# RWKV chunk products, inversion and products with the inverse as 64x64 blocks instead of masked 128x128 tiles

## What was changed

The masked 128x128 tiles become pairs of 64x64 blocks. The first block of a pair (the first chunk) lies in partitions 0 to 63, the second in partitions 64 to 127, and both use the same 64 columns. Every 128x128 product of the inversion becomes two 64x64 products, one on each half of the partitions. The pair products and the products with the inverse are made per head and chunk in the same way. The elementwise instructions of the inversion keep their number and go from 128x512 to 128x256 elements. In the first stage the masking goes from two 128x256 instructions for each unit to one 128x512 instruction for every two units, and ACT gets eight copies that gather the triangular factor. In the scan two operands are read from another layout; the products there stay the same. The new function has a last part for a caller that passes `join`; nothing here does, and it is cut below.

```diff
@@ -1497,12 +1497,11 @@
             rwkv_prepare(nc, T, A, h, hp, lora, tm, kr, bk, bonus, gate, end_decay, par, slots, gate_w)
             y = one.enter_context(sbuf(nc, "y", [P, S]))
             with ExitStack() as solve:
-                ltrb = solve.enter_context(sbuf(nc, "lt_rb", [P, UNITS, 2, P]))
-                akrk = solve.enter_context(sbuf(nc, "ak_rk", [P, UNITS, 2, P]))
+                pairs = solve.enter_context(sbuf(nc, "chunk_pairs", [P, UNITS, 2, 2, CH]))
                 wt = solve.enter_context(sbuf(nc, "w_turned", [P, NT, P]))
                 u = solve.enter_context(sbuf(nc, "u", [P, NT, P]))
-                rwkv_solve(nc, T, kr, bk, tm, ltrb, akrk, wt, u)
-                rwkv_scan(nc, T, kr, tm, ltrb, akrk, wt, u, end_decay, y)
+                rwkv_solve(nc, T, kr, bk, tm, pairs, wt, u)
+                rwkv_scan(nc, T, kr, tm, pairs, wt, u, end_decay, y)
             rwkv_finish(nc, T, A, h, hp, y, bonus, gate, ln_w, ln_b, out, slots, gate_w)
 
 
@@ -1727,95 +1726,105 @@
                 copy_out(dve, nc.vector.tensor_copy, 1)
 
 
-def rwkv_solve(nc, T, kr, bk, tm, ltrb, akrk, wt, u):
-    def lane(uu):
-        return uu % NT, slice((uu // NT) * RD, (uu // NT + 1) * RD)
+def rwkv_solve(nc, T, kr, bk, tm, pairs, wt, u):
+    CHUNKS = [slice(0, CH), slice(CH, P)]
 
     with ExitStack() as tmp:
-        inv = tmp.enter_context(sbuf(nc, "inv", [P, UNITS, P]))
-        inv_t = tmp.enter_context(sbuf(nc, "inv_t", [P, UNITS, P]))
-        xs = tmp.enter_context(sbuf(nc, "x_join", [P, UNITS, P]))
-        lm = tmp.enter_context(sbuf(nc, "l_join", [P, UNITS, P]))
-        ident4 = T.ident[:, :].rearrange("p (o n) -> p o n", o=1).to_broadcast([P, 4, P])
-        def level_mask(k):
-            return T.join_mask[:, k:k + 1, :].to_broadcast([P, 4, P])
-        with stage(nc, "pair_made", "low_made", "pair_used", "masked", "low_masked", "low_used", "inv_made", "inv_t_part", "inv_t_made") as (
-                block, pair_made, low_made, pair_used, masked, low_masked, low_used, inv_made, inv_t_part, inv_t_made):
+        lt = tmp.enter_context(sbuf(nc, "lt_halves", [P, UNITS, CH]))
+        inv = tmp.enter_context(sbuf(nc, "inv", [P, UNITS, CH]))
+        inv_t = tmp.enter_context(sbuf(nc, "inv_t", [P, UNITS, CH]))
+        xs = tmp.enter_context(sbuf(nc, "x_join", [P, UNITS, CH]))
+        lm = tmp.enter_context(sbuf(nc, "l_join", [P, UNITS, CH]))
+        groups = [(4 * g, 4, 0) for g in range(GROUPS)]
+        with stage(nc, "pair_made", "low_made", "masked", "low_masked", "lt_kept", "inv_made", "inv_t_part", "inv_t_made") as (
+                block, pair_made, low_made, masked, low_masked, lt_kept, inv_made, inv_t_part, inv_t_made):
+            steps = [(g, e) for g in range(NT // 2) for e in range(2)]
             @block.tensor
             def _(pe):
-                for uu in range(UNITS):
...
-                        mm.then_inc(low_made, 1)
+                for g in range(NT // 2):
+                    if g >= 2:
+                        pe.wait_ge(masked, 2 * (g - 1))
+                    for t in (2 * g, 2 * g + 1):
+                        for c, rows in enumerate(CHUNKS):
+                            toks = slice(t * P + c * CH, t * P + (c + 1) * CH)
+                            for e, ch in enumerate(CHUNKS):
+                                for kind in range(2):
+                                    at = ((t % 2) * 2 + kind) * P
+                                    last = nc.tensor.matmul(T.ps[2 * (g % 2) + e][rows, at:at + P], bk[ch, kind, toks], kr[ch, t, :, rows],
+                                                            start=True, stop=True)
+                                low = nc.tensor.matmul(T.ps[4 + e][rows, t * CH:(t + 1) * CH], kr[ch, t, 0, rows], bk[ch, 0, toks],
+                                                       start=True, stop=True)
+                    low.then_inc(pair_made, 1)
 
             @block.vector
             def _(dve):
-                for uu in range(UNITS):
...
-                                                ALU.mult).then_inc(low_masked, 1)
+                for i, (g, e) in enumerate(steps):
+                    dve.wait_ge(pair_made, g + 1)
+                    u0 = e * NT + 2 * g
+                    nc.vector.tensor_tensor(pairs[:, u0:u0 + 2, :, :, :].rearrange("p u k a n -> p (u k) (a n)"),
+                                            T.ps[2 * (g % 2) + e][:, :].rearrange("p (q n) -> p q n", q=4),
+                                            T.half_pair.to_broadcast([P, 4, P]), ALU.mult).then_inc(masked, 1)
+                for e in range(2):
+                    nc.vector.tensor_tensor(inv[:, e * NT:(e + 1) * NT, :], T.ps[4 + e][:, :].rearrange("p (q n) -> p q n", q=NT),
+                                            T.half_low.to_broadcast([P, NT, CH]), ALU.mult).then_inc(low_masked, 1)
+            @block.scalar
+            def _(act):
+                for i, (g, e) in enumerate(steps):
+                    act.wait_ge(masked, i + 1)
+                    u0 = e * NT + 2 * g
+                    nc.scalar.activation(lt[:, u0:u0 + 2, :], pairs[:, u0:u0 + 2, 0, 0, :], ACT.Copy).then_inc(lt_kept, 1)
 
             @block.gpsimd
             def _(pool):
-                for g in range(GROUPS):
...
-        av = xs
+                ident = T.half_ident
+                for i, (g, e) in enumerate(steps):
+                    us = slice(e * NT + 2 * g, e * NT + 2 * g + 2)
+                    pool.wait_ge(masked, i + 1)
+                    nc.gpsimd.tensor_tensor(inv_t[:, us, :], pairs[:, us, 0, 0, :], T.half_joins[:, 0:1, :].to_broadcast([P, 2, CH]), ALU.mult
+                                            ).then_inc(inv_t_part, 1)
+                    pool.wait_ge(inv_t_part, i + 1)
+                    nc.gpsimd.tensor_tensor(inv_t[:, us, :], ident.to_broadcast([P, 2, CH]), inv_t[:, us, :], ALU.subtract
+                                            ).then_inc(inv_t_made, 1)
+                for e in range(2):
+                    us = slice(e * NT, (e + 1) * NT)
+                    pool.wait_ge(low_masked, e + 1)
+                    nc.gpsimd.tensor_tensor(inv[:, us, :], ident.to_broadcast([P, NT, CH]), inv[:, us, :], ALU.subtract).then_inc(inv_made, 1)
+        invert_halves(nc, T, lt, inv, inv_t, xs, lm, groups, range(1, 6), lambda k, d: T.half_joins[:, k:k + 1, :])
+        av = xs[:, :, :].rearrange("p (t e) n -> p t (e n)", e=2)
         with stage(nc, "av_made", "av_kept", "u_made", "u_kept", "w_made", "w_kept") as (
                 block, av_made, av_kept, u_made, u_kept, w_made, w_kept):
+            heads = CHUNKS
             @block.tensor
             def _(pe):
-                by_tile = [(t, e * NT + t, slice(e * RD, (e + 1) * RD)) for t in range(NT) for e in range(2)]
-                for i, (t, uu, ch) in enumerate(by_tile):
-                    mm = nc.tensor.matmul(T.ps[t // 4][:, (t % 4) * P + ch.start:(t % 4) * P + ch.stop], akrk[:, uu, 0, :],
-                                          tm[:, 1, t, ch], start=True, stop=True)
-                    if i % 8 == 7:
+                for t in range(NT):
+                    for e, ch in enumerate(heads):
+                        for rows in CHUNKS:
+                            mm = nc.tensor.matmul(T.ps[t // 4][rows, (t % 4) * P + ch.start:(t % 4) * P + ch.stop],
+                                                  pairs[rows, e * NT + t, 1, 0, :], tm[rows, 1, t, ch], start=True, stop=True)
+                    if t % 4 == 3:
                         mm.then_inc(av_made, 1)
-                for i, (t, uu, ch) in enumerate(by_tile):
...
-                    if i % 8 == 7:
+                for t in range(NT):
+                    for e, ch in enumerate(heads):
+                        for c, rows in enumerate(CHUNKS):
+                            mm = nc.tensor.matmul(T.ps[4 + c][ch, t * CH:(t + 1) * CH], tm[rows, 0, t, ch], inv_t[rows, e * NT + t, :],
+                                                  start=True, stop=True)
+                mm.then_inc(w_made, 1)
+                for t in range(NT):
+                    if t % 4 == 0:
+                        pe.wait_ge(av_kept, t // 4 + 1)
+                    for e, ch in enumerate(heads):
+                        for rows in CHUNKS:
+                            mm = nc.tensor.matmul(T.ps[2 + t // 4][rows, (t % 4) * P + ch.start:(t % 4) * P + ch.stop],
+                                                  inv_t[rows, e * NT + t, :], av[rows, t, ch], start=True, stop=True)
+                    if t % 4 == 3:
                         mm.then_inc(u_made, 1)
 
             @block.scalar
@@ -1831,10 +1840,9 @@
 
             @block.vector
             def _(dve):
-                for g in range(2):
-                    dve.wait_ge(w_made, g + 1)
-                    nc.vector.tensor_copy(wt[:, 4 * g:4 * g + 4, :], T.ps[4 + g][:, :].rearrange("p (q n) -> p q n", q=4)
-                                          ).then_inc(w_kept, 1)
```

(164 more changed lines are left out.)

## What the kernel has to compute

```python
def _rwkv7_mix(p, mu, w0, w2, a0, a2, g2, k_k, k_a, r_k, ln_w, ln_b):
    ...
    def step(state, inp):
        r_t, w_t, k_t, v_t, kk_t, b_t = inp
        sa = jnp.einsum('bhij,bhj->bhi', state, -kk_t)
        state = (state * w_t[:, :, None, :] + sa[..., None] * b_t[:, :, None, :]
                 + v_t[..., None] * k_t[:, :, None, :])
        return state, jnp.einsum('bhij,bhj->bhi', state, r_t)

    state0 = jnp.zeros((B, RWKV_HEADS, RWKV_HEAD_DIM, RWKV_HEAD_DIM), f32)
    _, y = lax.scan(step, state0, xs)
    ...
```

## The kernel as it stood

| what | value |
|---|---|
| median of 3 runs | 6264.05 us (6260.63 to 6269.35) |
| the profiled execution's own time | 6263.3 us |
| its span | 6261.5 us |
| PE busy | 5298.1 us (85%) in 22113 instructions |
| PE weight loads busy | 2981.8 us (48%) in 22113 instructions |
| DVE / ACT / POOL busy | 1952.7 / 1365.2 / 737.8 us |
| mean granted TensorE clock | 0.913 of full speed |

### Its profile

How to read it: one execution, slowest core, us unless ns; L and a number is a source line. 1 busy time by engine, 2 the same in 40 slices (tenths; PEclk the granted TensorE clock), 3 DMA queues, 4 the chain that set the end, 5 groups by cost and what they waited for, 6 DMA issues and landing times. The chain is left out here.

```text
span 6261.5 us, 59049 instructions
## 1 busy us (share of the span) xinstructions
PE 5298.1 (85%) x22113; PEld 2981.8 (48%) x22113; DVE 1952.7 (31%) x3355; ACT 1365.2 (22%) x2114; POOL 737.8 (12%) x499
## 2 busy tenths in 40 slices
PE   6688898896989568799989768879788876999899
PEld 2264664742544344344434326577575642444344
DVE  5344343402620541211100144444432642111101
ACT  2122122101420540222200113223222420222200
POOL 0030230200010000000000013234220001000000
PEclk9898898898999779899999889889899998999999
DMA  3401000011011112111123111100110000111111
GB/s 78 77 6 32 25 8 27 18 44 26 1 52 41 35 47 62 34 40 37 37 84 102 57 39 34 39 26 14 39 31 7 1 14 28 38 39 37 39 37 49
DMA packets 301477, 231.89 MB, mean 37 GB/s; under 512 B 30211, under 2 KB 266550, under 8 KB 301238
## 3 DMA queue, kind: packets, MB, share of 16 engines
q1 hardware_dynamic: 301274, 228.95, 13.1%
HBM read 204.25 MB, written 24.67 MB: 37 GB/s over the span
## 5 line engine op out<-in xcount | busy, mean ns | idle before, releaser
L628 PE MATMUL psum<-ffn_in,up_slots 128*128 128x512 f32 x2816 | 1213.9, 594 | 65.9 <-DMA up_slots<-in_w_up_dram 41.6
L628 PEld LDWEIGHTS psum<-ffn_in,up_slots 128*128 128x128 f32 x2816 | 536.7, 191 | 743.0 <-issue 743.0
L665 DVE SCALAR_TENSOR_TENSOR conv<-u,conv_cols_a,conv 128x1024 f32<-128x1024 f32 x88 | 113.0, 1285 | 984.8 <-ACT conv L647 984.8
L442 PE MATMUL psum<-hidden,w_slots 128*128 128x512 f32 x704 | 305.1, 596 | 17.1 <-DMA w_slots<-in_w_down_dram 17.1
L2136 PE MATMUL psum<-hidden,w_slots 128*128 128x512 f32 x704 | 306.1, 596 | 10.7 <-DMA w_slots<-in_ffn_w_down_dram 10.7
L644 ACT ACTIVATE u<-psum 128x512 f32<-128x512 f32 x176 | 105.3, 598 | 894.0 <-PE psum L628 894.0
L2660 PE MATMUL psum<-h,w_slots 128*128 128x512 f32 (+1 forms) x576 | 224.4, 549 | 46.0 <-issue 43.8
L679 POOL TENSOR_TENSOR hidden<-conv 128x1024 f32 x44 | 103.1, 2342 | 1324.9 <-DVE conv L669 1324.9
L442 PEld LDWEIGHTS psum<-hidden,w_slots 128*128 128x128 f32 x704 | 134.7, 191 | 187.5 <-issue 169.6
L2136 PEld LDWEIGHTS psum<-hidden,w_slots 128*128 128x128 f32 x704 | 133.9, 191 | 177.5 <-issue 166.5
L1556 PE MATMUL psum<-x,w_slots 128*128 128x512 f32 x384 | 174.2, 617 | 35.0 <-issue 24.7
(11 more groups left out here) (543 smaller groups left out, 8505.4 us busy)
## 6 DMA issues: line engine op xcount, KB each, us to landing
mod_slots<-in_w_mod_dram SPq DMA_DIRECT2D x12, 2048.0 KB, 9.5
up_slots<-in_ffn_w_up_dram SPq DMA_DIRECT2D x44, 512.0 KB, 3.8
up_slots<-in_w_up_dram SPq DMA_DIRECT2D x44, 512.0 KB, 3.9
w_slots<-in_w_in_dram SPq DMA_DIRECT2D x38, 512.0 KB, 4.8
w_slots<-in_ffn_w_down_dram SPq DMA_DIRECT2D x8, 1408.0 KB, 12.6
w_slots<-in_w_down_dram SPq DMA_DIRECT2D x8, 1408.0 KB, 7.0
rows_in<-in_x_dram SPq DMA_DIRECT2D x16, 512.0 KB, 3.7
gate_w<-in_w_in_dram SPq DMA_DIRECT2D x16, 512.0 KB, 5.9
```

Source lines behind the costliest of these rows:

```text
L442: last = nc.tensor.matmul(T.ps[2 * s + j][:, :], slots[:, s, k, :], rhs(k)[:, j * HALF:(j + 1) * HALF], start=(k == 0), stop=(k == kt - 1))
L628: last = nc.tensor.matmul(T.ps[b][:, :], slots[:, q, k, :], h[:, k, j * HALF:(j + 1) * HALF], start=(k == 0), stop=(k == KD - 1))
L665: nc.vector.scalar_tensor_tensor(out=conv[:, q, :], in0=u[:, q, first:first + S], scalar=conv_w[first][:, bass.ds(col, 1)], in1=conv[:, q, :],
```

## Measured

Change in run time: -2.4%.

| | before | after |
|---|---|---|
| median time | 6263.76 us (6260.63 to 6269.35, 4 runs) | 6113.64 us (6108.94 to 6115.68, 4 runs) |
| ratio | | 0.9758, 95% interval 0.9741 to 0.9775 |
| span of the profiled execution | 6261.5 us | 6112.5 us |

The change saves 150 us, where 120 were forecast. A line of the page after: PE has 2560 records more and is busy 143 us less.

A forecast was written before the change was run, and what follows sets the result against it. The prediction took PE to bound the inversion and the pair products. Savings in the inversion, pair products, products with the inverse and POOL's edges gave 30 us in each of four passes, 120 in all: 6144 us, range 6085 to 6210.

The forecast's parts named there:

- PE limits the inversion: Inversion: PE busy all the time between 396 and 445 us at clock 0.97; DVE, ACT and POOL under half.
- Products on different halves overlap: Inversion: one 0.115 us record becomes two 64-column ones on different array halves, taking 0.066 us together.
- The inversion's gain: Inversion, each pass: 49 us become about 28, or 31 with waits for copies, so 18 us saved.
- waits for the copies of ACT and DVE: Inversion: shorter rounds hide these waits less well, so about 28 us become 31 (estimate).
- The pair products: Pair-product stage, each pass: three products in a row on one half overlap less; 16 us to about 12.
- The products with the inverse: Stage after the inversion, each pass: shrinks by about 6 us; 34 records alone took 6.5 us.
- POOL's shorter instructions at the stage edges: Two stage edges, each pass: POOL's half-size instructions give 2 us.
- The way to a slower kernel: Inversion runs at clock 0.50, copies' waits add some 3 to 5 us a pass; about 6275 us; slower: chance 0.03.
- the forecast of 30 us for each pass: All changed stages together save 30 us in each of four passes, 120 us in all; the scan stays.

## Afterwards

### Why the prediction was right, and where its terms were off

The main cause: two 64x64 products that share neither rows nor columns of the array run at the same time, so PE, which sets the pace of these stages, gets through the same product of four units in 0.47 us instead of 0.89. ("One half" below is one such 64x64 quarter of the array.) The inversion went from 53.8 to 31.3 us in each of four passes, and with it 90 of the 150 us (22.5 x 4). The rest came in the pair products (7.4 us a pass) and in the products with the inverse (8.1 us a pass).

- PE limits the inversion: right. With the elementwise instructions alone cut to half of their elements in the kernel before, the inversion took 53.2 us instead of 53.8, while DVE's work fell from 23.3 to 15.9 us.
- Products on different halves overlap: right, and shown at one clock. At a granted clock of 0.50, 0.86 us held 8 records when one half alone was used and 16 when the halves alternated. The prediction took 0.033 us for a record from the scan's 64x64 products, in a stretch at a granted clock of 1.00; the inversion settled at 0.029 at that clock. The Trainium skill, page "TensorEngine Tiling (Array Packing)", section "Key Properties", says that different tiles of the array can load weights and multiply in parallel; this trace agrees, by the 0.86 us for 8 and for 16 records.
- The inversion's gain, forecast as 18 us (49 to 31 in a stretch of it): it was 22.5 for the whole stage, 53.8 to 31.3 us. The 3 us that were put down for waits for the copies of ACT and DVE did not come: PE was busy for 29.44 of 29.60 us.
- The pair products, forecast from 16 to 12 us since three products in a row fall on one half: this is the term that was furthest off for its size. PE's part went from 17.1 to 9.3 us, a full overlap. With the same products reordered so that six in a row fall on one quarter of the array, it took 13.7 us and the kernel 6127.62 or 6129.51 us, by the order of the quarters. So the effect that was feared exists, but runs of three are short enough for it: the engine begins some records ahead on a part that is free (three, where the inversion's products of each half were put in a row). The old pair products went through all units of one head before the other, so they never alternated; whether alternating the heads alone would have brought as much is not shown.
- The products with the inverse, forecast as 6 us saved, gave 8.1. That the cause is the same here is argued and not shown, as no run took this stage apart. Streamed columns do not explain it: in the first of its three products the old ones streamed 64 columns already, as each new one does. At like clocks it still went from 6.5 us (0.55) to 3.5 us (0.51, second pass), and an old record of 64 columns took 0.19 us there, about as long as one of 128 would at that clock (0.20, an estimate: 0.111 by 0.55). Why it took so long is open.
- POOL's shorter instructions at the stage edges, forecast as 2 us, gave nothing. PE waited 6.5 us for POOL before the inversion and waits 7.0 now. The last two of POOL's subtractions kept their 128x512 elements (1260 ns each), and they come one after the other behind the last product. Lines of the kernel after, POOL in that stage, with busy us and mean ns:

```profile
L1791 POOL TENSOR_TENSOR inv_t<-constants,inv_t 128x128 f32<-128x128 f32 x8 | 3.6, 456 | 0.6
L1788 POOL TENSOR_TENSOR inv_t<-chunk_pairs,constants 128x128 f32<-128x128 f32 x8 | 3.6, 456 | 17.6 <-DVE chunk_pairs L1768 17.6
L1796 POOL TENSOR_TENSOR inv<-constants,inv 128x512 f32<-128x512 f32 x2 | 2.5, 1260 | 0.0
```

- The way to a slower kernel, an inversion at the lower clock, did not come: the granted clock was 0.93. Its price of 6275 us was also too high by the prediction's own terms, since it left out the 12 us a pass that were forecast for the other stages; with them it is some 6230 us (an estimate: 6264, and four times 4 less 12). With both halves at work 16 records took 0.86 us at 0.50, so the 896 records of the inversion would take about 48 us (an estimate), no more than the 53.8 of before. What did make the kernel slower was one half alone: with as many 64x64 products all on one half of the array the clock stayed at 0.50, the inversion took 97.6 us, and the kernel 6379.8 us, 116 more than before the change.

So the forecast of 30 us for each pass met 37.5. What stays open is the pace of one half alone at the upper clock: no run had it, since the clock did not rise in the two runs that used one half in the inversion.

### What to carry to other kernels

A masked 128x128 float32 product whose two off-diagonal blocks are thrown away is worth splitting into two 64x64 products, as long as PE sets the pace and the two fall on different halves of the array in turn. The order decides how much of it comes: alternate from product to product, or at least keep runs on one part of the array short (in the pair products three in a row lost nothing, and six lost over half of PE's gain: 13.7 us, where the change went from 17.1 to 9.3). With as many 64x64 products in the inversion all on one half, this kernel was slower than before (6379.8 us).

### What the runs showed of the hardware

- The granted clock did not follow PE's busy time alone. With products on one half of the array only, PE was busy for 48.02 of 49.30 us and the clock stayed at 0.50 to the end; with both halves in turn it rose to 1.00 within some 4 us of the inversion's start. The Trainium skill, page "TensorE: Matmul & The Clock Gate", section "What's actually happening", says that the gate goes by how busy PE has been. By the profile's busy time these two runs do not agree with it, and the measurement decides; whether the gate counts something else as busy is not shown.
- The old pair products, which use one half of the rows at a time, were seen at either level with PE busy all the time: at 1.00 for 16 us in each pass of the kernel before, and at 0.50 for 31.6 us in one pass of a run that shortened only the elementwise instructions of the next stage. In another pass of that run they began at 1.00 and fell to 0.50 after some 2 us. Once at 0.50 they stayed there to the end of the stage. The two passes cost 28.6 us more in this stage (29.4 and 31.6 us, where a pass at 1.00 took 16.2); the kernel's median was some 14 us above the one before.
- With six products in a row on each quarter of the array, PE's part of the pair products took 13.7 us whether the quarters that followed each other shared their rows or their columns (at every second seam; at the others they shared neither).
